# A decoder layer on eight cores: the per-layer gate's weight slabs cast in block 0's own gate stage

## The chip, the cores and the metric

The kernel runs on the 8 cores of one Trainium2 chip, each core on one of the 8 sequences of the batch, with a copy of all weights. Nothing is exchanged between cores. The metric is the device time of the slowest core in microseconds (us), as a median over runs.

## The reference

One layer; x is (8, 2048, 1024), p is (1, 8, 2048, 256), all float32:

```python
h = rms_norm(x, g_mix)
z = h @ w_in + b_in                       # u_a, u_b, gate_a, gate_b
y_a = s5_mixer(u_a, ...)                  # diagonal complex scan, gelu, GLU
y_b = rglru_mixer(u_b, ...)               # conv of width 4, gated linear scan
x = x + (gate_a * (y_a @ w_a_out) + gate_b * (y_b @ w_b_out)) @ w_o
h2 = rms_norm(x, g_ffn)
x = x + (silu(h2 @ w_ffn_gate) * (h2 @ w_ffn_up)) @ w_ffn_down
gate_p = sigmoid(rms_norm(x, g_ple_gate) @ w_ple_gate + b_ple_gate)
e = rms_norm(p @ w_ple, g_ple)
x = x + gate_p * e
return rms_norm(x, g_final)
```

The per-layer gate of the title is `gate_p`; its weight `w_ple_gate` is 1024 x 1024.

## The kernel before, in words

A core's 2048 tokens go in 4 blocks of 512. Each block runs through the mixers, the merge, the output projection (`wo`), the feed-forward (`ff` up, `dn` down), the per-layer embedding (`pe`) and the per-layer gate (`pg`). The order is written out by hand: `OPENING` lists block 0's mixers, `BESIDE` says which steps of block b+1 stand beside which step of block b, and `order()` makes one list of steps of both. Each engine walks this one list and does its own part of every step, in order, with semaphores between the engines. So whatever an engine waits for holds back all that it has later in the list.

**Weights.** They lie in HBM as float32 in 64 entries of 128 x 2048 (`wall_d`, 1 MB each). SBUF has 9 slots of 128 x 2048 bf16 (512 KB each), and `slab_table` lists every slab that the steps need, in the order of use; a slab takes the slot that comes free first. Only a DMA issued from POOL turns float32 into bf16. There are three ways for an entry:

- cast and written back: in block 0 POOL casts it from `wall_d` into its slot (`issue`, line 757), and SP writes the slot to the bf16 copy `w_bf` in HBM (line 740); from block 1 on SP fetches it from there (`fetch`, line 667). `copied` holds these.
- cast twice (`LATER`, every second slab of the feed-forward's up part): the write-back is left to block 1.
- `AHEAD`: POOL copies it from `wall_d` to `w_bf`, HBM to HBM, during the opening (line 789), one entry at each of eleven steps of block 0: eight `ri`, two `k6` and one `sym`. SP then fetches it in block 0 too. Before the change these are the second half of `dn` (6), `E_PL` (the embedding's weight) and the four of the per-layer gate, `E_PG` to `E_PG + 3`.

A slab's cast stands at step `min(free + 4, max(used - 1, free))` of the list, where `free` is the step that last reads the slot's former slab and `used` the one that first reads the new one; a fetch stands at `free`; a write-back at `max(used - 4, begun + 4)`. Each first waits for its slot (`slot_free`): for TensorE's last matmul on the former slab, and, where that slab was written back, for the landing of the write-back (`dcopy`). SP and POOL are in order here as elsewhere.

**POOL** has other work in its list: the roots of the norms (lines 762 and 764, two small steps behind ScalarE's sum of squares, ahead of VectorE's scaling), block 0's cast of the scan's output to bf16 (line 817), and the product of the skip weights with the S5 input (`sya`, line 829), which VectorE adds at line 1532 and ScalarE then puts through gelu (`syb`, line 1190).

**The gate stage** (`pg`, lines 1065 to 1083): for each of 4 token tiles two halves of 8 matmuls of 128 x 512 and one for the bias. The first half of tile 0 reads slab 0 and, from its fifth matmul on, slab 1; the second half reads slabs 2 and 3 in the same way, so that all four must be there within 4 us. Around it stand the norm (`nq`, `ns`, `nt`), `px` (VectorE, line 1606, which empties the bank), and block 2's first steps (`xq`, `xs`, `xt`, `ua`).

Of the kernel before, what the change touches and what calls it, by code (L numbers as in the profile page):

```python
# [34 lines left out]
E_UA, E_UB, E_GA, E_PA, E_GB, E_PB, E_WO, E_FF, E_DN, E_PL, E_PG, E_GL, NENT = 0, 2, 6, 10, 12, 16, 20, 24, 46, 58, 59, 63, 64  # L35
# [2 lines left out]

HALF_COLS = ((0, 1), (2,))
LATER = tuple(range(E_FF + 1, E_DN, 2))  # L40
AHEAD = tuple(range(E_DN + 6, E_DN + 12)) + (E_PL,) + tuple(range(E_PG, E_PG + 4))


OPENING = (
# [330 lines left out]
def build_nc():  # L375
# [52 lines left out]
    for key, n in slab_of.items():  # L428
        entry = slabs[n][0]
        if entry in LATER and key[1] == 0:  # L430
            only_cast.append(n)
        elif entry >= 0 and entry not in copy_of and entry not in AHEAD:
            copies[slot_at[n]] += 1
# [21 lines left out]
    with ExitStack() as es:  # L455
# [95 lines left out]
        def S(i):  # L551
            return stmp[:, i * 512:(i + 1) * 512]
# [7 lines left out]
        def blk(buf, k):  # L560
            return buf[:, k * TB:(k + 1) * TB]
# [4 lines left out]
        def lru_buf(b, m, q):  # L566

            lent = hm[(b + 1) % 2][:].bitcast(F32)
            if m % 2 == 0:
                return lent[:, q * 512:(q + 1) * 512]  # L570
            return lent[:, 1536:2048] if q == 0 else F(1 + q)
# [32 lines left out]
        def v3(ap):  # L604
            return ap.rearrange("q (i c) -> q i c", c=NCH)
# [7 lines left out]
        def u_groups(f):  # L613

            return U[:, (f // 2) * 1024:(f // 2 + 1) * 1024].rearrange("q (i g c) -> q i g c", g=2, c=NCH)[:, :, f % 2, :]
# [4 lines left out]
        def fill_of(group):  # L620
            _, _, last, k, _ = at[group]
            return filled[last], k + 1

        def drain_of(group):
            _, _, last, k, _ = at[group]
            return drained[last], k + 1
# [19 lines left out]
        def slot_free(e, n):  # L646

            end = slab_end[before[n]]
            if isinstance(end, int):
                e.wait_ge(dn_pe, end)  # L650
            else:
                e.wait_ge(*fill_of(end))
            if before[n] in copied:
                e.wait_ge(dcopy[slot_at[n]], 16 * copy_of[copied[before[n]]][1])

        @block.sync
        def sp(e):
            def fetch(n):

                entry, size = slabs[n]  # L660
                slot_free(e, n)
                if entry in AHEAD:
                    e.wait_ge(dahead, 16 * len(AHEAD))
                else:
# [85 lines left out]
        def pool(e):  # L750
            def issue(n):

                if n >= NSLOT:
                    slot_free(e, n)
                entry, size = slabs[n]
                src = wall_d[entry] if entry >= 0 else p_d[-1 - entry]
                e.dma_start(out=slots[slot_at[n]][:, 0:size], in_=src[:, 0:size]).then_inc(dcast[slot_at[n]], 16)  # L757

            def root(ready, c):

                e.wait_ge(*ready)
                e.tensor_scalar(out=rcol[:, c:c + 1], in0=stat[:, c:c + 1], scalar1=1.0 / D, scalar2=EPS, op0=ALU.mult, op1=ALU.add).then_inc(root_p, 1)  # L762
                e.wait_ge(root_p, 2 * roots[steps[n]] + 1)
                e.tensor_tensor(out=rcol[:, c:c + 1], in0=rcol[:, c:c + 1], in1=half_col, op=ALU.pow).then_inc(root_p, 1)  # L764

            for n, (kind, b, i, j) in enumerate(steps):
# [17 lines left out]
                elif kind == "xs" and b == 0 and i == 3:  # L784
                    for k in range(3, NSLOT):
                        issue(k)
                elif b == 0 and (kind in ("ri", "k6") or kind == "sym" and i == 0):
                    for entry in AHEAD[i if kind == "ri" else 8 + i if kind == "k6" else 10:][:1]:
                        e.dma_start(out=wb_d[entry][:, 0:SLOT], in_=wall_d[entry]).then_inc(dahead, 16)
                elif kind == "glm" and b == 1 and i == 0:  # L790
                    e.wait_ge(*fill_of(("zt", 1, 3)))
                    e.dma_start(out=bpg[:], in_=bpg_d).then_inc(dbpg, 16)
                elif kind == "xq":
                    if b == 0 and i == 0:
                        e.wait_ge(set_v, SET_V["init"])
                    root((xq_a, 4 * b + i + 1), i)
                elif kind == "nq":
                    root((nq_a, 8 * b + 4 * i + j + 1), 4 + 4 * i + j)
                elif kind == "pq":
                    root((pq_a, 4 * b + i + 1), 12 + i)  # L800
                elif kind == "fq" and b == NB - 1 and i == 3:
                    v0 = 2 * roots[steps[n]]
                    e.wait_ge(fq_a, 4 * b + i + 1)
                    e.tensor_scalar(out=stat[:, 19:20], in0=stat[:, 19:20], scalar1=1.0 / D, scalar2=EPS, op0=ALU.mult, op1=ALU.add).then_inc(root_p, 1)
                    e.wait_ge(fq_a, 4 * b + i + 2)
                    e.wait_ge(root_p, v0 + 1)
                    e.tensor_scalar(out=rcol[:, 19:20], in0=stat[:, 20:21], scalar1=1.0 / D, scalar2=stat[:, 19:20], op0=ALU.mult, op1=ALU.add).then_inc(root_p, 1)
                    e.wait_ge(root_p, v0 + 2)
                    e.tensor_tensor(out=rcol[:, 19:20], in0=rcol[:, 19:20], in1=half_col, op=ALU.pow).then_inc(root_p, 1)
                elif kind == "fq":  # L810
                    root((fq_a, 4 * b + i + 1), 16 + i)
                elif kind == "le" and b == 0:
                    v0 = 8 * i
                    for k in range(2):
                        m = 2 * i + k
                        e.wait_ge(lru_v, v0 + 5 + k)
                        e.tensor_copy(out=blk(A3, m), in_=lru_buf(b, m, 2)).then_inc(a3_done, 1)
                elif kind == "sya":
                    if b > 1:
                        e.wait_ge(du_r[i // 2], 128 * (b - 1))  # L820
                    else:
                        for q in range(4):
                            e.wait_ge(*drain_of(("ut", b, q)))
                    e.wait_ge(s5_v, 21 * (2 * b + i // 2 + 1) if b > 0 else 42)
                    if b == 0 and i >= 2:
                        e.wait_ge(gout_a, i - 1)
                    if i == 0 and b == 0:
                        e.wait_ge(dset, 16 * 3)
                    e.tensor_tensor(out=v3(S(2 * (i % 2))), in0=u_groups(i), in1=dtab[:, 16 * (i // 2):16 * (i // 2) + 16].rearrange("q (i g) -> q i g", g=2)[:, :, i % 2:i % 2 + 1].broadcast_to([128, 8, NCH]),
                                    op=ALU.mult).then_inc(ud_p, 1)  # L830
# [883 lines left out]
```

## Time and profile before

| | us |
|---|---|
| median of 3 runs | 1104.94 |
| lowest of 3 runs | 1104.79 |
| the profiled execution, its own time | 1102.95 |
| span of its slowest core (core 5), from the first to the last instruction | 1101.4 |
| spans of its eight cores | 1096.7 to 1101.4 |

The page and the views of the trace come from one execution, of its slowest core; times in them count from that core's first instruction. Block 0's opening runs to about 197 us, its feed-forward to 380 us, its gate stage from 390 to 409 us. A row of a timeline has the start, the duration, the engine, the line and operation, the tiles, the number of instructions, and in brackets the idle time of the engine before it with what ended it. The engines of the rows are PE (TensorE), DVE (VectorE), ACT (ScalarE), POOL (GpSimd) and SP (SyncE); the last only issues DMAs here.

### The profile page before, as it was taken

What the parts mean: (1) busy time and instruction counts of PE and PEld (TensorE: products, weight loads), DVE (VectorE), ACT (ScalarE), POOL (GpSimd) and SP (SyncE); (2) the same over time, 40 slices, a digit from 0 to 9 for tenths busy, and PEclk for the clock granted to TensorE, in tenths of its full rate; (3) what the DMA queues carried; (4) which work ended last, traced back from release to release, by engine and by line L of the source; (5) the groups of instructions that cost most, each with busy time, mean ns of one, the idle gap of its engine ahead of it and who ended that gap; (6) DMA issues with size and microseconds to landing.
All of it is one profiled execution on the core that took longest, in us unless ns stands there. A gap on an engine that the chain in (4) does not pass through costs nothing.

```text
span 1101.4 us, 18751 instructions; the slowest of 8 cores (1096.7 to 1101.4 us)
## 1 busy us (share of the span) xinstructions
PE 991.8 (90%) x6016; PEld 483.9 (44%) x6016; DVE 653.2 (59%) x988; ACT 524.8 (48%) x754; POOL 145.4 (13%) x278
## 2 busy tenths in 40 slices
PE   1737959998998989999999999999999999999995
PEld 1224424553443444456444444464444444644442
DVE  4798876526785674856685556647865563411145
ACT  3465664336656463246676552256773432311124
POOL 5110322211111220020011110010000110100011
PEclk9866969999999999999999999999999999999998
DMA  9999899999997629759985649745444477455431
GB/s 203 217 186 169 131 135 241 250 194 226 192 178 230 200 101 285 224 121 235 230 236 154 201 133 276 262 118 189 137 132 146 152 228 249 134 193 154 115 106 77
DMA packets 75839, 202.07 MB, mean 183 GB/s; under 512 B 24416, under 2 KB 26592, under 8 KB 75744
## 3 DMA queue, kind: packets, MB, share of 16 engines
q1 hardware_dynamic: 63216, 159.21, 45.2%
q0 software_dynamic: 11952, 40.80, 25.0%
q8 instruction: 52, 0.85, 0.3%
q10 hardware_dynamic: 576, 0.85, 0.3%
q14 instruction: 43, 0.35, 0.1%
HBM read 203.62 MB, written 43.78 MB: 225 GB/s over the span
## 4 chain that ended last, share of the span: by engine, by line
PE 71%; DVE 10%; issue 8%; ACT 7%; DMA 2%; POOL 1%; DVEq 0%; SPq 0%; ACTq 0%; POOLq 0%
PE ps L858 40%; PE ps L1040 7%; PE ps L1050 5%; PE ps L1013 5%; PE ps L1078 4%; PE ps L1025 4%; PE ps L865 2%; DMA x_res<-x 2%; DVE lcx L1444 2%; PE ps L1062 1%; PE ps L970 1%; ACT hm L1092 1%; PE ps L965 1%; ACT L1092 1%; PE ps L890 1%
## 5 line engine op out<-in xcount | busy, mean ns | idle before, releaser
L858 PE MATMUL ps<-h,slot 128*128 128x512 bf16 x1216 | 269.0, 379 | 0.1
L858 PE MATMUL ps<-hm,slot 128*128 128x512 bf16 x896 | 224.6, 402 | 13.9 <-ACT hm L1092 4.6
L858 PEld LDWEIGHTS ps<-h,slot 128*128 128x128 bf16 x1216 | 118.4, 98 | 142.4 <-issue 1.7
L858 PEld LDWEIGHTS ps<-hm,slot 128*128 128x128 bf16 x896 | 90.1, 102 | 130.6 <-issue 38.6
L1580 DVE TENSOR_TENSOR hid<-ftmp,ps 128x512 bf16<-128x512 f32 x88 | 59.0, 683 | 131.3 <-ACT ftmp L1092 68.7
L1092 ACT ACTIVATE hid<-ps,hcol 128x512 f32<-128x512 f32 x58 | 39.7, 687 | 101.9 <-PE ps L858 101.8
L1040 PE MATMUL ps<-slot,hid 128*128 128x512 bf16 x384 | 87.5, 384 | 0.0
L1092 ACT ACTIVATE ftmp<-ps 128x512 f32<-128x512 f32 x88 | 51.2, 596 | 63.7 <-PE ps L858 55.7
L1444 DVE SCALAR_TENSOR_TENSOR lcx<-a2r,colp_sb,lcx 128x512 f32<-128x512 bf16 (+1 forms) x96 | 74.5, 776 | 10.3
L762 POOL TENSOR_SCALAR rcol<-stat 128x1 f32<-128x1 f32 x79 | 21.9, 277 | 382.1 <-ACT hid L1220 138.5
L1050 PE MATMUL ps<-slot,hid 128*128 128x512 bf16 x320 | 72.3, 379 | 0.0
L757 POOL DMA_DIRECT2D slot<-wall x64 | 35.6, 559 | 270.8 <-PE ps L858 200.4
L1092 ACT ACTIVATE hm<-ps,hcol 128x512 f32<-128x512 f32 x48 | 31.5, 685 | 75.5 <-PE ps L890 44.7
L1557 DVE SCALAR_TENSOR_TENSOR hid<-hid,ps 128x512 f32<-128x512 f32 x48 | 32.6, 684 | 57.0 <-PE ps L858 56.8
L1078 PE MATMUL ps<-slot,h 128*128 128x512 bf16 x256 | 60.5, 379 | 1.5 <-DVE ftmp L1606 1.1
L858 PE MATMUL ps<-A,slot 128*128 128x512 bf16 x256 | 59.5, 379 | 0.0
L1013 PE MATMUL ps<-slot,hid 128*128 128x512 bf16 x256 | 57.5, 379 | 0.9 <-DVE hid L1551 0.5
L1040 PEld LDWEIGHTS ps<-slot,hid 128*128 128x128 bf16 x384 | 37.6, 99 | 45.4 <-issue 2.3
L1220 ACT ACTIVATE hid<-x_res 128x1024 bf16<-128x1024 f32 x32 | 33.7, 1054 | 43.4 <-DVE x_res L1564 25.9
L1585 DVE TENSOR_TENSOR x_res<-x_res,ps 128x512 f32<-128x512 f32 x32 | 21.9, 685 | 48.2 <-PE ps L1050 48.2
L1576 DVE SCALAR_TENSOR_TENSOR xnf<-x_res,rcol,gB 128x1024 bf16<-128x1024 f32 x32 | 41.0, 1281 | 15.5 <-POOL rcol L764 15.5
L858 PE MATMUL ps<-w,slot 128*128 128x512 bf16 x192 | 47.0, 379 | 1.0 <-ACT w L1092 1.0
(204 smaller groups left out, 1371.8 us busy)
## 6 DMA issues: line engine op xcount, KB each, us to landing
slot<-w_bf SPq DMA_DIRECT2D x185, 512.0 KB, 5.1
slot<-wall POOLq DMA_DIRECT2D x63, 512.0 KB, 14.7
w_bf<-slot SPq DMA_DIRECT2D x52, 512.0 KB, 10.8
x_res<-x SPq DMA_DIRECT2D x16, 512.0 KB, 10.7
out<-x_res SPq DMA_DIRECT2D x15, 512.0 KB, 7.3
w_bf<-wall POOLq DMA_DIRECT2D x11, 512.0 KB, 20.2
stmp<-x SPq DMA_DIRECT2D x10, 512.0 KB, 6.0
gB<-gains SPq DMA_DIRECT2D x8, 512.0 KB, 10.1
```

What stands on the lines that cost most here:

```text
L757: e.dma_start(out=slots[slot_at[n]][:, 0:size], in_=src[:, 0:size]).then_inc(dcast[slot_at[n]], 16)
L858: mm = e.matmul(bank, lhsT=w[:, c0 + k * step:c0 + k * step + 128], rhs=rhs(k), start=(k == 0), stop=(k == kt - 1))
L1013: mm = e.matmul(bank[:, hf * 512:(hf + 1) * 512], lhsT=blk(hid, k)[:, i * 128:(i + 1) * 128], rhs=w[:, (k % 4) * 512:(k % 4 + 1) * 512], s ...
L1025: mm = e.matmul(bank[:, i * 256:(i + 1) * 256], lhsT=w[:, q * 1024 + k * 128:q * 1024 + (k + 1) * 128], rhs=blk(h2, k)[:, i * 256:(i + 1) ...
L1040: mm = e.matmul(bank, lhsT=blk(hid, k)[:, tt * 128:(tt + 1) * 128], rhs=w[:, (k % 4) * 512:(k % 4 + 1) * 512], start=(k == 0), stop=False)
L1050: mm = e.matmul(bank, lhsT=blk(hid, k)[:, j * 128:(j + 1) * 128], rhs=w[:, (k % 4) * 512:(k % 4 + 1) * 512], start=False, stop=(k == 21))
L1078: e.matmul(half, lhsT=blk(h2, k)[:, i * 128:(i + 1) * 128], rhs=w[:, (k % 4) * 512:(k % 4 + 1) * 512], start=(k == 0), stop=False)
L1092: e.activation(out=out, in_=in_, func=func, **kw).then_inc(drained_by(group), 1)
L1220: e.activation(out=gate_tmp(0).bitcast(BF16), in_=xr_tile(j), func=AF.Square, accum_out=stat[:, w:w + 1]).then_inc(nq_a, 1)
L1444: e.scalar_tensor_tensor(out=acc if k < 3 else xcb[i % 2], in0=ub[:, k:k + TB], scalar=col(C_CONVW + 8 * k + i), in1=acc, op0=ALU.mult, op ...
L1576: e.scalar_tensor_tensor(out=xnf[:, (j % 2) * D:(j % 2 + 1) * D], in0=xr_tile(j), scalar=rcol[:, w:w + 1], in1=gB[:], op0=ALU.mult, op1=AL ...
L1580: e.tensor_tensor(out=blk(hid, i), in0=F(i % 2), in1=bank_of(("fu", b, i)), op=ALU.mult).then_inc(drained_by(("fu", b, i)), 1)
```

## The change

The four entries of the per-layer gate leave `AHEAD`, which has seven entries then. They become slabs that are cast and written back in block 0. The condition on the copies' steps becomes `ri` alone, the first seven:

```diff
-AHEAD = tuple(range(E_DN + 6, E_DN + 12)) + (E_PL,) + tuple(range(E_PG, E_PG + 4))
+AHEAD = tuple(range(E_DN + 6, E_DN + 12)) + (E_PL,)
...
-                elif b == 0 and (kind in ("ri", "k6") or kind == "sym" and i == 0):
+                elif b == 0 and kind == "ri" and i < len(AHEAD):
                     for entry in AHEAD[i if kind == "ri" else 8 + i if kind == "k6" else 10:][:1]:
                         e.dma_start(out=wb_d[entry][:, 0:SLOT], in_=wall_d[entry]).then_inc(dahead, 16)
```

The slots stay as they were. A fetch of an `AHEAD` entry waits for all copies, seven now instead of eleven. By the rules above the four casts come to stand, in POOL's part of the list, at `xt` 0 of block 2, `pa` 2, and (two) `nq` 0 of the gate's norm; the fetches stood, in SP's part, at `dnm` 1 and 2 of the second half and at `pe` 3. The four write-backs stand at `nq` 2. TensorE, VectorE and ScalarE keep their order.

POOL in block 0's opening, before, from the casts of the second `le` (lines 817) to the products of the last `sya`; `w_bf<-wall` is a copy from HBM to HBM, `slot<-wall` a cast into a slot:

```order
40 L817 CAST A<-hm 128x512
41 L817 CAST A<-ftmp 128x512
42 L789 DMA w_bf<-wall 128x2048 x2
43 L757 DMA slot<-wall 128x2048
44 L829 TENSOR_TENSOR stmp<-w,dtab 128x512
45 L757 DMA slot<-wall 128x2048
46 L789 DMA w_bf<-wall 128x2048
47 L829 TENSOR_TENSOR stmp<-w,dtab 128x512
48 L789 DMA w_bf<-wall 128x2048
49 L757 DMA slot<-wall 128x2048
50 L829 TENSOR_TENSOR stmp<-w,dtab 128x512 x2
```

The same place in the changed kernel:

```order
38 L817 CAST A<-hm 128x512
39 L817 CAST A<-ftmp 128x512
40 L789 DMA w_bf<-wall 128x2048
41 L757 DMA slot<-wall 128x2048
42 L829 TENSOR_TENSOR stmp<-w,dtab 128x512
43 L757 DMA slot<-wall 128x2048
44 L829 TENSOR_TENSOR stmp<-w,dtab 128x512
45 L757 DMA slot<-wall 128x2048
46 L829 TENSOR_TENSOR stmp<-w,dtab 128x512 x2
```

Three copies are gone here, two of them from ahead of the second product; the fourth that goes stood ahead of these rows.

POOL from the load of the gate's bias (`bpg`) to the gate's norm, in the changed kernel; the pairs of lines 762 and 764 are roots, in the order `pq` 2, `xq` 1, `xq` 2, `pq` 3, `nq` 0, `nq` 1:

```order
81 L792 DMA bpg_sb<-bpg 128x512
82 L757 DMA slot<-wall 128x2048
83 L762 TENSOR_SCALAR rcol<-stat 128x1
84 L764 TENSOR_TENSOR rcol<-rcol,cst 128x1
85 L762 TENSOR_SCALAR rcol<-stat 128x1
86 L764 TENSOR_TENSOR rcol<-rcol,cst 128x1
87 L757 DMA slot<-wall 128x2048
...
94 L757 DMA slot<-wall 128x2048 x2
95 L762 TENSOR_SCALAR rcol<-stat 128x1
96 L764 TENSOR_TENSOR rcol<-rcol,cst 128x1
```

Before, this stretch has the load of the bias and the root pairs, and no other DMA. The last two casts stand behind the root of `nq` 0 and ahead of that of `nq` 1.

SP at the end of block 0, as a piece of the difference; `stmp<-x` is block 2's input, `slot<-w_bf` a fetch, `w_bf<-slot` a write-back:

```order
 L667 DMA slot<-w_bf 128x2048 x2
-L688 DMA stmp<-x 128x1024
-L667 DMA slot<-w_bf 128x2048 x2
-L688 DMA stmp<-x 128x1024
-L667 DMA slot<-w_bf 128x2048 x10
+L688 DMA stmp<-x 128x1024 x2
+L667 DMA slot<-w_bf 128x2048 x3
+L740 DMA w_bf<-slot 128x2048 x4
+L667 DMA slot<-w_bf 128x2048 x5
```

Four fetches are gone, and four write-backs stand between three fetches of block 1 and the next five.

## Rows read from the trace of the kernel before

**Rows 1.** The page, chain that ended last: share of the span by engine.

```profile
PE 71%; DVE 10%; issue 8%; ACT 7%; DMA 2%; POOL 1%; DVEq 0%; SPq 0%; ACTq 0%; POOLq 0%
```

**Rows 2.** Waits of PE, 110 to 420 us: total, times, longest; the first two of 21.

```profile
PE ps L935 <- ACT h L1092: 8.1, 1, 8.1
PE ps L890 <- DVE lcx L1444: 3.8, 1, 3.8
```

**Rows 3.** Busy time in two stretches; the last three columns: granted clock, DMA share, GB/s.

```profile
200.00:340.00 140.00, 128.66 (x858) 64.24 (x856) 84.75 (x152) 75.45 (x106) 19.90 (x37) 0.98 1.00 206
...
380.00:412.00 32.00, 28.28 (x171) 14.03 (x170) 22.98 (x22) 19.44 (x27) 9.49 (x18) 1.00 0.34 125
```

**Rows 4.** Timeline of PE, 385 to 412 us: the gate's halves.

```profile
390.78 1.89 PE L1078 MATMUL ps<-slot,h 128*128 128x512 bf16 x8 [0.17 <-issue]
...
393.16 1.89 PE L1078 MATMUL ps<-slot,h 128*128 128x512 bf16 x8
...
405.48 1.89 PE L1078 MATMUL ps<-slot,h 128*128 128x512 bf16 x8 [1.10 <-DVE ftmp L1606]
```

**Rows 5.** Line 667 (SP's fetches), 381 to 383 us.

```profile
L667 SPq DMA_DIRECT2D slot<-w_bf x2: 322/324/325, 381.3 to 381.8; - x2
...
DMA to landing us min/median/max: 5.2/5.6/6.0
```

**Rows 6.** Timeline of POOL, 133 to 143 us.

```profile
136.64 1.16 POOL L789 DMA_DIRECT2D w_bf<-wall  x2
...
139.94 0.53 POOL L789 DMA_DIRECT2D w_bf<-wall  x1
140.48 1.06 POOL L829 TENSOR_TENSOR stmp<-w,dtab 128x512 f32<-128x512 bf16 x1
```

**Rows 7.** Timeline of DVE, 130 to 168 us.

```profile
137.27 4.83 DVE L1444 SCALAR_TENSOR_TENSOR lcx<-a2r,colp_sb,lcx 128x512 f32<-128x512 bf16 x3
```

**Rows 8.** The page, costliest groups: count, then busy us, mean ns of one.

```profile
L1444 DVE SCALAR_TENSOR_TENSOR lcx<-a2r,colp_sb,lcx 128x512 f32<-128x512 bf16 (+1 forms) x96 | 74.5, 776 | 10.3
```

**Rows 9.** Timeline of POOL, 385 to 396 us: the roots of nq 0 and nq 1.

```profile
385.96 0.19 POOL L762 TENSOR_SCALAR rcol<-stat 128x1 f32<-128x1 f32 x1 [3.38 <-ACT hid L1220]
386.30 0.55 POOL L764 TENSOR_TENSOR rcol<-rcol,cst 128x1 f32<-128x1 f32 x1
387.31 0.97 POOL L762 TENSOR_SCALAR rcol<-stat 128x1 f32<-128x1 f32 x1 [0.46 <-ACT hid L1220]
388.43 1.40 POOL L764 TENSOR_TENSOR rcol<-rcol,cst 128x1 f32<-128x1 f32 x1
```

**Rows 10.** Line 757 (POOL's casts), 111 to 112 us.

```profile
L757 POOL DMA_DIRECT2D slot<-wall x1: 539/539/539, 111.5 to 111.5; - x1
...
DMA to landing us min/median/max: 6.7/6.7/6.7
```

**Rows 11.** Line 757, 494 to 496 us.

```profile
L757 POOL DMA_DIRECT2D slot<-wall x2: 535/580/625, 494.5 to 495.1; - x2
...
DMA to landing us min/median/max: 9.6/11.0/12.4
```

**Rows 12.** Line 667, 390 to 392 us.

```profile
L667 SPq DMA_DIRECT2D slot<-w_bf x3: 319/320/324, 390.7 to 391.7; - x3
...
DMA to landing us min/median/max: 3.4/4.3/5.4
```

**Rows 13.** Timeline of PE, 333 to 351 us.

```profile
338.36 0.38 PE L890 MATMUL ps<-lcx,wi_sb 128*128 128x512 bf16 x1 [2.55 <-DVE hid L1580]
338.59 5.30 PE L1040 MATMUL ps<-slot,hid 128*128 128x512 bf16 x16
```

**Rows 14.** Line 740 (SP's write-backs), 344 to 347 us.

```profile
DMA to landing us min/median/max: 6.8/7.8/8.3
```

**Rows 15.** Timeline of DVE, 385 to 393 us.

```profile
391.14 0.68 DVE L1585 TENSOR_TENSOR x_res<-x_res,ps 128x512 f32<-128x512 f32 x1
```

**Rows 16.** Timeline of DVE, 109 to 118 us.

```profile
113.57 1.28 DVE L1462 TENSOR_TENSOR_SCAN hm<-hm,carry_lru 128x512 f32<-128x512 f32 x1
```

## The prediction

> **What bounds the kernel now.** I read the chain that ended last first: TensorE holds 71% of it and DMA 2% [rows 1]. Next, who TensorE waits for from 110 to 420 us, the stretch that holds every step the change touches. The longest are 8.1 us for ScalarE and 3.8 us for VectorE [rows 2]; of the 21 rows of that view none names a DMA. Then the stages: the DMA engines are 1.00 busy from 200 to 340 us and 0.34 from 380 to 412 us [rows 3]. So up to 340 us they are full and yet late for nobody, and block 0's per-layer gate, at 390 us, stands in a stretch where they have room. There TensorE runs almost without a gap: the first half of `pg` 0 starts at 390.78, its second half at 393.16, and the next idle time is 1.10 us at 405.48 [rows 4].
>
> The four slabs must be in their slots by these times. Eight matmuls take 1.89 us with the last one's drain [rows 4], and 1.73 without it, so slab 0 is read from 390.78, slab 1 from 391.6, slab 2 from 393.16, slab 3 from 394.0. Now they come as bf16 from `w_bf`, the last two issued by SP at 381.3 and 381.8 and landed 5.2 and 6.0 us later [rows 5]: at 386.5 and 387.8, over 6 us early.
>
> **The change, part by part.**
>
> Removed in the opening: four HBM-to-HBM copies, three of them in the five microseconds from 136.64 on: one of the two issued there, that of 139.94, and one behind it. On POOL each costs 0.53 to 0.58 us of issue [rows 6]. Two stand before the second multiply of line 829 (140.48), so that one comes 1.1 us earlier. What is late there is VectorE: its three steps of line 1444 took 4.83 us together [rows 7], where 776 ns each is the mean of all 96 [rows 8], 2.5 us more than 3 x 0.776 = 2.3. Two multiplies of POOL, 1.06 us each, fall inside these 4.83 us, so I read the excess as VectorE held up by them. Moved forward they are still inside. ScalarE's next step waits for VectorE's sum behind it, and TensorE for ScalarE (the 8.1 us above), so what VectorE gains goes on to TensorE. Ends: 0 (the multiplies still cover the three steps) and -1.1 us (the whole shift). I take -0.3: the three steps begin at 137.27, and with the multiplies at 137.8 and 139.4, held twice for 1.06 us, they end at 137.3 + 2.3 + 2.1 = 141.7 instead of 142.1.
>
> The DMA engines lose four copies of 1 MB read and 0.5 MB written, in a full stretch. Since no wait of TensorE names a DMA, I cost it at 0. Were such a wait hidden in a row that names another engine, the gain could be 1 or 2 us.
>
> Moved: the load. Slabs 0 and 1 are issued by POOL behind the end of their predecessors' matmuls, as SP did, at about 373.5 and 379.6; their casts have 17 and 12 us, and I cost them at 0. POOL's roots of `xq` and `pq` behind them are held for 0.5 us of issue at 379.6; the root there already stands until VectorE is through, so 0.
>
> Slabs 2 and 3 are what matters. SP issued them once `pe` 3 was done, at 381.3; POOL does it behind the root of `nq` 0, in its own order. That root ends at 386.85 (386.30 + 0.55) [rows 9], so the casts are issued at 386.9 and 387.4: 5.6 us later than now, with 6.3 and 6.6 us left until TensorE reads them. How long a cast lands after its issue: the shortest of a whole slab in a quiet moment is 6.7 us, at 111.5 [rows 10]; two issued in a row, with three fetches and a write-back shortly ahead of them, took 9.6 and 12.4 [rows 11]. Here three fetches of block 1 follow them at 390.7 to 391.7, where they land in 3.4 to 5.4 us today [rows 12], and now share the DMA engines with the casts. By the first row slab 3 lands at 394.1, 0.1 us late; by the second at 399.8, 5.8 us late. Below nothing it can't go: the fetches of today are in time already. The pair is the nearer row, since two casts and three fetches meet here as well, but the fetches come 3 us behind and not ahead, so I take 8.5 and 11.0 us: slab 2 at 395.4, slab 3 at 398.4. TensorE waits 2.2 us for slab 2, runs four matmuls (0.9 us), waits 2.1 us for slab 3: 4.4 us in all.
>
> The clock: behind a wait of 2.55 us at 338.36, sixteen matmuls took 5.30 us [rows 13] instead of 2 x 1.73 with a drain of 0.16, 3.6 us: 1.7 us more. The waits here are of that size; I take 1.2, ends 0 and 1.7.
>
> Does anything give these 5.6 us back? ScalarE reads `pg` 1's bank only when TensorE has filled it, and the next square, root and norm of block 2 stand behind it on ScalarE, POOL and VectorE, up to TensorE's wait at 405.48. All of that shifts by as much. So nothing.
>
> POOL's two issues also push the root of `nq` 1, 387.31, by 1.1 us at most. That root already took 0.97 and 1.40 us for its two steps instead of 0.19 and 0.55 [rows 9], beside VectorE, so I expect 0.4 us; the transposes that need it come at 392.7, where there is over 0.8 us in hand. Cost 0, up to 0.5 if all of it shows.
>
> The write-backs: SP now waits for each landing and then issues four, between the fetches of 390.7 and those behind `pg` 3. SP has nothing else to do from 391.7 to 409.7. Four write-backs in a row took 6.8 to 8.3 us [rows 14], so the last, issued at about 398.5, lands by 407, before the fetch that waits for it. Cost 0; if that cover were gone, block 1's first slabs would be late by the difference.
>
> Sum: -0.3 + 4.4 + 1.2 = +5.3 us. Against the profiled execution, 1102.95 us (span 1101.4), that gives 1108.3. The median of the runs shown, 1104.94, is 2.0 above the profiled one, and a changed kernel's runs should be too: 1104.94 + 5.3 = 1110.2 us, within 2%, which is about what a measurement of this kernel can tell from no change.
>
> **Rivals.**
>
> Hidden after all, not slower. The DMA engines stand at 0.34 in this stretch, so the casts may run as the quiet one did: slab 2 at 393.6, slab 3 between 394.1 and 395. The stall is then 0.1 to 1 us without loss of clock, and the opening's 0.3 to 1.1 us outweighs it: 1104.0 to 1105.5. It decides as soon as slab 3 lands within 7 us of its issue. For it: the empty DMA engines from 387.8 to 390.7. Against it: two casts in a row have been that quick nowhere in the rows. The Trainium skill, "DMA: Bandwidth & Descriptors", Anatomy of one DMA, puts such a DMA at 2.0 us and its bytes over 436 GB/s; an estimate from it is 4.4 us for the 1 MB that is read, which would hide both; the 6.7 us of the quiet cast disagrees, and the measurement decides.
>
> Starved casts, much slower. VectorE is busy 23.0 of the 32 us here [rows 3], and after the root of `nq` 0 it works through to the end of a step at 391.14 + 0.68 = 391.8 [rows 15]. If POOL can't set a cast going while VectorE works, both start at 391.8, and with 6.7 us and about 3 us behind it slab 3 lands at 401.5: 7.5 us of stall and 1.7 of clock, +8.9 net, 1113.8; with the fetches against it 1117. Against it: the cast of 111.5 was issued while VectorE ran two-input steps one after the other, one of them at 113.57 [rows 16], and was the quick one. The Trainium skill, "SBUF — State Buffer", SBUF: two separate sides, says that a DMA issued from POOL can't get its descriptors written while VectorE runs an operation in a two-port mode; under Who interferes with whom it leaves two-input operations out of this. By that rule the steps here, all with two inputs, starve nothing, and the row at 111.5 agrees.
>
> Faster by the opening. Four copies fewer in a full stretch and a POOL that is through sooner give back 2 us or more, and the casts are nearly in time: 1102 to 1104. Against it: no wait for a DMA.
>
> That the change does not do what it says is excluded: the order shows the four copies gone and the four casts and write-backs there.
>
> **How the numbers follow.** Stall of 2.5 to 7.5 us with its clock, as worked out: 0.62, 1107 to 1113. Hidden: 0.17. Starved or worse: 0.13. Faster by the opening: 0.06. The rest 0.02. The likeliest gives 1110.2. The range reaches down to the hidden case and up into the starved one: 1104 to 1116 leaves out some 0.17. No case comes near 2% (22 us) on either side: faster 0.01, same 0.97, slower 0.02.
>
> **What would show it.** Right: TensorE idle twice inside `pg` 0's second half, a DMA of `slot<-wall` named as the releaser, 3 to 6 us together; casts issued at about 387 (or as much earlier as the opening gains) landing after 8 to 12 us; the matmuls behind it slow at a lower granted clock; nothing late in block 1. Wrong: no idle time there (hidden), casts landing 14 us or more after issue (starved), a wait of `mg` 1 for a slab (the write-backs do show), or the span up to 390 us shorter by more than 1.1 us (the opening matters more than I say).

## The result and the profile after

The changed kernel's median is 1112.85 us (3 runs, 1111.47 to 1113.43), against 1104.94 before: +7.9 us, ratio 1.007 with a 95% interval of 1.0041 to 1.0099, so 4.5 to 10.9 us slower and within 2%. It was forecast as 1110.2, between 1104 and 1116. The ratio and its interval, here and in the table below, leave out runs in a slower state, such as one of the three before, which took 1203.56 us. The profiled execution, 1113.43 us, is the slowest of its three, where the profiled one before was under the median; so the rows below divide up more than the 7.9 us.

Spans and granted clock of four of its cores; the page and the views below are of core 2 unless another is named:

```profile
core 2: 1111.9 us, clock 0.960
core 3: 1101.4 us, clock 0.963
core 4: 1108.7 us, clock 0.963
...
core 7: 1099.0 us, clock 0.968
```

The eight spans lie between 1099.0 and 1111.9, where they were within 4.7 us of each other before. So something came in that strikes some cores and not others.

TensorE's waits from 110 to 420 us (total, times, longest), which answer to [rows 2]:

```profile
PE ps L935 <- ACT h L1092: 10.3, 1, 10.3
...
PE ps L1078 <- DMA slot<-wall: 3.1, 2, 2.9
...
PE ps L865 <- DVE hid L1590: 2.3, 1, 2.3
```

The second row shown is new: a gate slab's cast is waited for, as no DMA was before. The third has a DMA behind it too, as will be seen. The first lies in the opening; it reads 8.1 in [rows 2], but between the cores it goes from 8.1 to 10.3 before and from 8.2 to 10.3 here.

One row of TensorE's timeline of before that was not shown, from its core 5, the last part of the feed-forward (line 1050):

```profile
380.15 4.48 PE L1050 MATMUL ps<-slot,hid 128*128 128x512 bf16 x20
```

The same step and what follows it in the changed kernel, with the gate's halves, which answer to [rows 4]:

```profile
382.13 4.48 PE L1050 MATMUL ps<-slot,hid 128*128 128x512 bf16 x20
388.86 0.81 PE L865 MATMUL ps<-ident_bf,lcx 128*128 128x128 bf16 x8 [2.25 <-DVE hid L1590]
389.46 4.49 PE L1050 MATMUL ps<-slot,hid 128*128 128x512 bf16 x13
...
396.07 1.89 PE L1078 MATMUL ps<-slot,h 128*128 128x512 bf16 x8 [0.17 <-issue]
...
398.92 1.02 PE L1078 MATMUL ps<-slot,h 128*128 128x512 bf16 x4 [0.29 <-DMA slot<-wall]
402.79 1.86 PE L1078 MATMUL ps<-slot,h 128*128 128x512 bf16 x4 [2.85 <-DMA slot<-wall]
...
415.88 1.89 PE L1078 MATMUL ps<-slot,h 128*128 128x512 bf16 x8 [1.10 <-DVE ftmp L1606]
```

These rows divide the 10.5 us between the two slowest cores (1111.9 and 1101.4):

- up to the row of 382.13: 2.0 us (380.15 before). This row starts anywhere from 375.4 to 380.2 us on the cores before and from 376.3 to 382.1 here, so this part can't be put down to the change;
- from there to the gate's first matmul: 13.94 us instead of 390.78 - 380.15 = 10.63, so 3.3 us;
- from it to the row behind the wait for line 1606, "the gate's stretch" below: 415.88 - 396.07 = 19.81 us instead of 14.70 [rows 4], so 5.1 us;
- behind it: 1111.9 - 415.88 = 696.0 instead of 1101.4 - 405.48 = 695.9. Nothing.

**The gate's stretch.** The two waits are 0.29 + 2.85 = 3.1 us. The casts of slabs 2 and 3 were issued right behind the root of `nq` 0, as forecast. Line 757 on core 2 and, below, on core 3:

```profile
L757 POOL DMA_DIRECT2D slot<-wall x2: 535/568/602, 391.5 to 392.2; - x2
...
  PE ps L1078: 3.1, 2
...
DMA to landing us min/median/max: 7.2/8.9/10.5
```

```profile
L757 POOL DMA_DIRECT2D slot<-wall x2: 535/568/602, 385.6 to 386.2; - x2
...
  PE ps L1078: 1.0, 1
...
DMA to landing us min/median/max: 5.6/6.6/7.6
```

Slab 2 took 7.2 us and slab 3 10.5 on core 2, 5.6 and 7.6 on core 3; over the eight cores slab 3 took 7.6 to 11.3. Of the rest, 2.0 us, some 0.3 is drain: the end of the last matmul ahead of a wait, which the next matmul would have covered (core 3's eight, cut in two by its wait, took 1.03 + 1.02 us instead of 1.89). The other 1.6 is the clock. It shows most on core 0, whose only wait is 4.14 us, ended at 395.27 (windows of core 0; the last three columns are granted clock, DMA share, GB/s):

```profile
388.00:392.00 4.00, 3.13 (x20) 1.45 (x19) 2.56 (x4) 2.38 (x5) 1.80 (x4) 1.00 1.06 145
392.00:396.00 4.00, 0.73 (x2) 0.28 (x3) 0.77 (x1) 0.00 (x0) 0.00 (x0) 0.74 0.98 213
396.00:400.00 4.00, 4.00 (x17) 1.96 (x16) 1.23 (x1) 1.94 (x2) 0.00 (x0) 0.50 0.99 398
```

The granted clock fell while TensorE waited (0.95 from 393 to 394 us, 0.50 from 394 to 395), to the lower of its two levels, 1.2 GHz; it was still 0.50 from 396 to 400 and 1.00 from 401. The stretch is 21.7 us, 7.0 more than 14.7: 4.1 are the wait, 0.2 the drain and 2.7 the clock.

**Ahead of the gate.** The 3.3 us begin at ScalarE, at the input of block 2 (a row of ScalarE's timeline, and line 688 of SP):

```profile
384.13 1.06 ACT L1146 ACTIVATE lcx<-stmp 128x1024 bf16<-128x1024 f32 x1 [3.86 <-DMA stmp<-x]
```

```profile
L688 SPq DMA_DIRECT2D stmp<-x x1: 332/332/332, 375.2 to 375.2; - x1
...
  ACT lcx L1146: 3.9, 1
...
DMA to landing us min/median/max: 8.7/8.7/8.7
```

The load of `x` was issued 0.6 us ahead of slab 0's cast (375.82) and took 8.7 us. VectorE's step behind it came late, TensorE waited 2.25 us for that one, and its thirteen matmuls then took 4.49 us, at a granted clock of 0.50 from 390 to 392 us, where before the same thirteen took 2.97. Core 4 has the same, with 4.39 us; core 0 waits 0.4 and five cores not at all. Before, four cores waited 0.2 to 1.2 us here.

### The profile page after: what moved, and what is told of

Same layout as the page of the kernel before. It is cut to its first block, busy times and chain, and to the rows that moved or that the text cites. A ratio compares the mean times of both kernels' runs of the same rounds, so it can differ in the third digit from the quotient of the medians.

```text
span 1111.9 us, 18755 instructions; the slowest of 8 cores (1099.0 to 1111.9 us)
## 1 busy us (share of the span) xinstructions
PE 993.7 (89%) x6016; PEld 484.3 (44%) x6016; DVE 653.2 (59%) x988; ACT 524.7 (47%) x754; POOL 145.4 (13%) x278
## 4 chain that ended last, share of the span: by engine, by line
PE 70%; DVE 10%; issue 8%; ACT 7%; DMA 3%; POOL 1%; DVEq 0%; SPq 0%; ACTq 0%; POOLq 0%
PE ps L858 39%; PE ps L1040 6%; PE ps L1050 5%; PE ps L1013 5%; PE ps L1078 4%; PE ps L1025 4%; DVE lcx L1444 2%; DMA x_res<-x 2%; PE ps L865 2%; PE ps L1062 1%; DMA slot<-wall 1%; PE ps L970 1%; ACT hm L1092 1%; PE ps L965 1%; ACT L1092 1%
## 5 line engine op out<-in xcount | busy, mean ns | idle before, releaser
L858 PE MATMUL ps<-hm,slot 128*128 128x512 bf16 x896 | 222.0, 399 | 13.9 <-ACT hm L1092 4.6
L1040 PE MATMUL ps<-slot,hid 128*128 128x512 bf16 x384 | 88.3, 387 | 0.0
L1444 DVE SCALAR_TENSOR_TENSOR lcx<-a2r,colp_sb,lcx 128x512 f32<-128x512 bf16 (+1 forms) x96 | 74.7, 778 | 10.2
L757 POOL DMA_DIRECT2D slot<-wall x68 | 37.9, 560 | 279.1 <-PE ps L858 218.1
L1050 PE MATMUL ps<-slot,hid 128*128 128x512 bf16 x320 | 73.8, 385 | 0.0
L1013 PE MATMUL ps<-slot,hid 128*128 128x512 bf16 x256 | 57.5, 379 | 1.0 <-DVE hid L1551 0.7
## 6 DMA issues: line engine op xcount, KB each, us to landing
w_bf<-slot SPq DMA_DIRECT2D x56, 512.0 KB, 10.7
```

Source lines behind the costliest of these rows:

```text
L858: mm = e.matmul(bank, lhsT=w[:, c0 + k * step:c0 + k * step + 128], rhs=rhs(k), start=(k == 0), stop=(k == kt - 1))
L1013: mm = e.matmul(bank[:, hf * 512:(hf + 1) * 512], lhsT=blk(hid, k)[:, i * 128:(i + 1) * 128], rhs=w[:, (k % 4) * 512:(k % 4 + 1) * 512], s ...
L1040: mm = e.matmul(bank, lhsT=blk(hid, k)[:, tt * 128:(tt + 1) * 128], rhs=w[:, (k % 4) * 512:(k % 4 + 1) * 512], start=(k == 0), stop=False)
L1050: mm = e.matmul(bank, lhsT=blk(hid, k)[:, j * 128:(j + 1) * 128], rhs=w[:, (k % 4) * 512:(k % 4 + 1) * 512], start=False, stop=(k == 21))
L1444: e.scalar_tensor_tensor(out=acc if k < 3 else xcb[i % 2], in0=ub[:, k:k + TB], scalar=col(C_CONVW + 8 * k + i), in1=acc, op0=ALU.mult, op ...
```

## Experiments

**Theories.** A, of the prediction: the pair of slabs 2 and 3 is issued too late, behind `nq` 0's root; the rest of the change costs nothing. Against it: the casts of slabs 0 and 1 or the opening (the first four runs), and the write-backs (theory H). What makes slab 3's cast long on some cores came up later: the three fetches of block 1 behind it (G) or the pair itself (I). Each ratio is to the kernel before, timed beside it. "The gate's stage" in the expectations is VectorE's, from the first scaling of `nq` 0 (line 1576) to the first of line 1606, 9.53 us before. The table has TensorE's gate stretch as defined above, from each core's timeline (14.7 us on all eight before; 0.2 is added where the record of its first matmul is missing), and slab 3's time from issue to landing:

| kernel | ratio (95% interval) | gate's stretch, cores 0 to 7, us | slab 3, cores 0 to 7, us |
|---|---|---|---|
| the change | 1.007 (1.0041 to 1.0099) | 21.7 19.3 19.8 15.8 19.7 15.9 21.8 16.1 | 10.8 9.4 10.5 7.6 10.5 7.7 11.3 7.9 |
| e1_early | 1.0008 (0.9996 to 1.0021) | 14.7 on seven, 15.0 | 10.1 to 13.2, 0.2 late on one core |
| e2_cast23 | 1.0067 (1.0051 to 1.0084) | 15.9 21.8 15.2 22.2 15.9 22.2 16.1 22.3 | 7.7 11.0 7.0 11.9 7.7 11.9 7.9 11.7 |
| e3_cast01 | 0.9997 (0.9984 to 1.0011) | 14.7 on all | a fetch |
| e4_opening | 0.999 (0.9975 to 1.0005) | 14.7 on all | a fetch |
| e5_late_fetch | 1.005 (1.0035 to 1.0065) | 19.4 21.7 21.7 21.5 21.6 19.6 22.3 20.9 | 9.6 11.2 11.1 10.5 11.0 10.2 11.7 11.1 |
| e6_no_writeback | 1.0065 (1.005 to 1.008) | 20.0 15.9 16.1 22.1 15.2 19.6 15.4 19.9 | 10.4 7.7 7.9 11.1 7.0 10.2 7.2 10.3 |
| e8_held | 0.9999 (0.9983 to 1.0015) | 16.8 15.2 15.3 16.5 15.3 15.5 15.9 19.4 | 8.6 7.0 7.1 8.3 7.1 7.3 7.7 9.6 |
| e9_one_late | 1.000 (0.9982 to 1.0018) | 14.9 15.8 14.7 14.9 15.3 15.4 15.3 14.7 | 7.3 8.2 6.9 7.3 7.7 7.8 7.7 7.1 |
| e10_held_full | 1.0013 (1.0003 to 1.0022) | 15.3 18.8 17.4 21.5 15.7 16.4 15.6 16.2 | 7.1 8.9 9.2 10.7 7.5 8.2 7.4 8.0 |

**The pair cast early.** The changed kernel with the two late casts at the step that frees their slots:

```diff
-            begun[n] = min(free + 4, max(used[n] - 1, free))
+            begun[n] = free if E_PG + 2 <= slabs[n][0] < E_GL else min(free + 4, max(used[n] - 1, free))
```

> The casts of slabs 2 and 3 stand at pe 3 in POOL's list, not behind the root of nq 0, so they are issued at about 381 us, 5.5 us sooner. Theory A (the gate's stall is only the late issue of this pair): slab 3 lands by 394 even if it takes 11 to 13 us, the time from the gate's first norm to px 0, 9.5 us before and 10.7 to 15.4 in the changed kernel, falls to 9.5 to 10.5 on every core, and the total to within 0 to 4 us of the kernel before. Rival B (the casts are slow because four of them share the DMA engines with block 2's input loads and block 1's fetches, so that an earlier issue only makes the others late): the pair takes 14 us or more, or the input of block 2's tiles lands later, and the time gained before px 0 is lost between the feed-forward's last product and the first norm (49.4 to 50.3 us before, up to 53.7 in the changed kernel); the total stays 5 us or more above the kernel before.

The gate's cost is gone, and with it the time, though these casts took 10.1 to 13.2 us. What stays is the input's lateness, here on core 3 (line 688), and 0.6 to 2.3 us on three other cores:

```profile
L688 SPq DMA_DIRECT2D stmp<-x x2: 332/332/333, 376.1 to 383.7; - x2
...
  ACT lcx L1146: 2.8, 1
...
DMA to landing us min/median/max: 7.7/8.0/8.3
```

Something new is there too. POOL now issues the two casts, 1.14 us, ahead of the root of `pq` 3, and VectorE waits for that root: the first row is core 2 of e1_early, the second core 3 of the changed kernel.

```profile
383.16 1.28 DVE L1590 SCALAR_TENSOR_TENSOR hid<-ps,rcol,gC 128x1024 f32<-128x1024 f32 x1 [1.82 <-POOL rcol L764]
...
381.50 1.28 DVE L1590 SCALAR_TENSOR_TENSOR hid<-ps,rcol,gC 128x1024 f32<-128x1024 f32 x1 [0.75 <-POOL rcol L764]
```

TensorE's stretch ahead of the gate, 10.6 us in the changed kernel on a core whose input is in time, is 11.7 on the six cores here that show no more than this; with one cast moved (e9_one_late) it is 11.15.

**The pair alone, and the other pair alone.** The kernel before, with two of the four slabs left in `AHEAD`:

```diff
-AHEAD = tuple(range(E_DN + 6, E_DN + 12)) + (E_PL,) + tuple(range(E_PG, E_PG + 4))
+AHEAD = tuple(range(E_DN + 6, E_DN + 12)) + (E_PL, E_PG, E_PG + 1)        # e2_cast23
+AHEAD = tuple(range(E_DN + 6, E_DN + 12)) + (E_PL, E_PG + 2, E_PG + 3)    # e3_cast01
```

> Slabs 0 and 1 are copied ahead and fetched as before the change; slabs 2 and 3 alone are cast in the gate stage and written back. Theory A: the stall in the gate stays as it was, 1 to 6 us between the first norm and px 0, and the wait for block 2's input that cores 2 and 4 showed (3.5 us between the feed-forward's last product and the first norm) is gone, so that this stretch is at most 50.3 us on all cores. Total 1 to 7 us above the kernel before. Rival C (the casts of slabs 0 and 1 ahead of the pair are what makes the pair late): the stall is under 1 us too.

> Slabs 2 and 3 are copied ahead and fetched as before the change; slabs 0 and 1 alone are cast and written back. Theory A: no stall inside the gate on any core (9.5 us from the first norm to px 0), while one or more of the eight cores still wait 2 to 4 us for block 2's input, behind slab 0's cast; total 0 to 4 us above the kernel before, from the slowest core alone. Rival D (that wait is chance and not the casts): the stretch up to the first norm stays at 50.3 us or less on all cores and the total is that of the kernel before.

Slabs 2 and 3 alone bring the whole cost. Core 3 of e2_cast23, TensorE's timeline:

```profile
395.23 1.02 PE L1078 MATMUL ps<-slot,h 128*128 128x512 bf16 x4 [0.90 <-DMA slot<-wall]
400.47 1.87 PE L1078 MATMUL ps<-slot,h 128*128 128x512 bf16 x4 [4.22 <-DMA slot<-wall]
```

Slabs 0 and 1 alone cost at most 1.2 us by the interval; three cores waited 0.6 to 2.5 us for the input, and four waited before.

**The opening alone.** The changed kernel with the gate reading another weight's entries, so that the four copies are gone and no cast takes their place:

```diff
-                add(("pg", b, q), E_PG + q, 2048, ("pg", b, 3))
+                add(("pg", b, q), E_PB + q, 2048, ("pg", b, 3))
```

> The opening's part alone: the four copies are left out of the opening, and the gate's slabs are fetched from w_bf at the places of the kernel before; they are the slabs of w_b_out, which block 0 has written there, so the gate multiplies by other weights. Prediction's step: 0.3 us gained (0 to 1.1) between the casts of the second scan and TensorE's work behind them. Rival E (the DMA engines' load in the opening costs time that no wait shows): 2 us or more faster than the kernel before. Rival F (nothing): within 0.2 us in every stretch, the total that of the kernel before.

Between -2.8 and +0.6 us, so the four copies cost 2.8 us at most. One of its cores waited 2.0 us for block 2's input, with no cast near it. In the changed kernel itself, core 2, POOL's timeline, and VectorE's for the last row:

```profile
136.06 0.65 POOL L789 DMA_DIRECT2D w_bf<-wall  x1
136.69 0.54 POOL L757 DMA_DIRECT2D slot<-wall  x1
137.24 1.07 POOL L829 TENSOR_TENSOR stmp<-w,dtab 128x512 f32<-128x512 bf16 x1
...
138.84 1.42 POOL L829 TENSOR_TENSOR stmp<-w,dtab 128x512 f32<-128x512 bf16 x1
```

```profile
136.69 4.99 DVE L1444 SCALAR_TENSOR_TENSOR lcx<-a2r,colp_sb,lcx 128x512 f32<-128x512 bf16 x3
```

The second product did move up, to 2.2 us behind the start of VectorE's three steps, from 3.2 [rows 6, 7]. The three steps still took 4.99 us (4.83 before): both products still lie inside them.

**Fetches later.** The changed kernel with the three fetches of block 1 (`ga`, `pa`, `gb`) at the step `pg` 0 3:

```diff
-            fetch_at.setdefault(free, []).append(n)
+            late = list(slab_of)[n] in (("ga", 1, 0), ("pa", 1, 0), ("gb", 1, 0))
+            fetch_at.setdefault(steps.index(("pg", 0, 3, 0)) if late else free, []).append(n)
```

> The changed kernel, with block 1's first three fetches (ga, pa, gb) moved behind the last tile of the gate; the casts and write-backs stay. In the changed kernel slab 3 landed 7.6 to 7.9 us after its issue on three cores and 9.4 to 11.3 on five. Theory G (the fetches slow the casts, on the own core or on another): slab 3 lands within 8 us on all cores, the time from the gate's first norm to px 0 is at most 11 us everywhere (9.5 before the change, 10.7 to 15.4 behind it), and the total comes to 1 to 4 us above the kernel before. Rival H (the write-backs do): as in the changed kernel, 10 to 11 us on some cores, total 5 to 9 us above. Rival I (two casts in a row are that slow by themselves): the same as H here.

This changed two things. SP, no longer held by the fetches' slots, issued the write-backs of slabs 0 and 1 earlier, and those met the pair: slab 3 took 9.6 us or more on all eight cores. So it decided nothing between H and G.

**No write-backs.** The changed kernel with the gate's slabs cast in block 0 and never written back; the gates of blocks 1 to 3 read the slabs of `w_b_out` in their place:

```diff
+                add(("pg", b, q), E_PB + q if b else E_PG + q, 2048, ("pg", b, 3))
...
+        if (entry in LATER or E_PG <= entry < E_GL) and key[1] == 0:
             only_cast.append(n)
...
+        elif entry >= 0 and entry not in copy_of and entry not in AHEAD and not E_PG <= entry < E_GL:
```

> The changed kernel without the four write-backs; the gates of blocks 1 to 3 fetch the slabs of w_b_out from w_bf and so multiply by other weights, with the same instructions. Theory G (the fetches): slab 3 still lands 9 to 11 us after its issue on some cores, the gate stage up to 15 us there. Rival H (the write-backs): within 8 us on all cores, the gate stage at most 11 us, total 1 to 4 us above the kernel before. Rival I: as in the changed kernel.

H falls: 1.0065 without any write-back. A repeat of this kernel with the edit of e5_late_fetch on top was meant to take the fetches away as well:

> Both at once: no write-backs (blocks 1 to 3 multiply by the slabs of w_b_out in the gate) and block 1's first three fetches behind the gate, so that in the gate stage the pair of casts has the DMA engines to itself, but for block 2's input. Theories G and H: slab 2 lands within 6.5 us and slab 3 within 8 us on all cores, the gate stage is 9.9 to 11 us, total 0.5 to 3 us above the kernel before: what is left is the late issue by itself. Rival I (two casts in a row are that slow by themselves, whatever lies beside them): slab 3 lands 9 to 11 us after its issue on some cores and the gate stage still comes to 14 or 15 us there.

It did not do so: with no write-back ahead of them, SP issued the fetches some 3.4 us behind slab 3's cast, as in the changed kernel. It measured 1.0064 (1.0046 to 1.0082), the same kernel in effect, and slab 3 at 7.2 to 11.7 us.

**The fetches held.** So a wait was put ahead of those three fetches, in the kernel without write-backs (e8_held), and then in the whole changed kernel (e10_held_full), where it holds the write-backs too. Lines 757 and 1078 are 759 and 1080 there:

```diff
+                if list(slab_of)[n] in (("ga", 1, 0), ("pa", 1, 0), ("gb", 1, 0)):
+                    e.wait_ge(*fill_of(("pg", 0, 1)))
                 e.dma_start(out=slots[slot_at[n]][:, 0:size], in_=wb_d[entry][:, 0:size]).then_inc(dfetch[slot_at[n]], 16)
```

> The changed kernel without its four write-backs, as before (blocks 1 to 3 multiply by other weights in their gate, the same work), and in addition SP holds its three fetches of block 1 until TensorE has filled the first bank of pg 0 1, so that no transfer of this core is issued from the last cast to the use of its slab. Open is why slab 3's cast takes 7 to 8 us on some cores and 10 to 12 on others. If the three fetches behind it slow it (theory G): 8 us or less on all eight cores, the gate's stage (first norm to the first px) 9.9 to 11 us on all, and the slowest core's time within 0.3% of the kernel before or up to 1 us above. If it is the pair itself beside the pair of the neighbouring core (theory I): 9.5 us or more still on at least three cores and 7 to 8 on others, the stage at 14 to 15.5 us there, and the ratio again 1.005 to 1.008. The fetches are then 3 to 8 us late for block 1's first slabs, which begin to be read some 20 us later, so they cost nothing by either theory.

> The whole changed kernel, write-backs included, with one addition: SP holds its three fetches of block 1 until TensorE has filled the first bank of pg 0 1, and so also the four write-backs behind them. If the three fetches are what made slab 3's cast late and the cast itself is only 0.6 to 1.5 us late without them (theory G, as in the run without write-backs): slab 3 lands 7 to 9 us after its issue, the gate's stage is 10 to 12 us (one core perhaps 13.5), and the ratio is 0.998 to 1.002; the write-backs, now at about 405 us, meet the fetches behind pg 3 and block 1's first slabs have 10 us in hand, so they cost nothing. If the late pair costs as such (theory I): 1.004 to 1.008. If the write-backs, moved behind the hold, make the slots' next slabs late: TensorE waits for slabs in block 1's merge, 1 us or more, and the ratio is above 1.002 with a gate's stage of 10 to 12 us.

Most of the cost went, though in the whole kernel 0.3 to 2.4 us are left: 0.9999 and 1.0013, where all kernels with the late pair and the fetches stand at 1.0064 and above (e5_late_fetch, with write-backs beside it, at 1.005). Slab 3 is at 8.6 us or less on seven cores of the first and on five of the second. Of that G is right. But the two are not down to the 8 us on all cores that G asked for: core 7 of e8_held had 9.6, core 3 of e10_held_full 10.7. That core, TensorE's timeline:

```profile
396.06 1.02 PE L1080 MATMUL ps<-slot,h 128*128 128x512 bf16 x4 [1.78 <-DMA slot<-wall]
399.23 1.86 PE L1080 MATMUL ps<-slot,h 128*128 128x512 bf16 x4 [2.14 <-DMA slot<-wall]
```

Its pair was under way from 387.8 to 399.1. Of its windows the one in which nothing else of the core's was, and below it the same of core 0 of that execution, whose pair was issued at 386.2 and 386.8 and landed after 5.1 and 7.1 us:

```profile
392.00:396.00 4.00, 2.28 (x17) 1.16 (x15) 2.57 (x4) 2.40 (x5) 1.80 (x4) 1.00 0.97 143
```

```profile
388.00:392.00 4.00, 3.62 (x23) 1.83 (x23) 3.42 (x5) 2.75 (x4) 1.87 (x3) 1.00 1.01 198
```

The DMA engines of both are full, yet on core 0 they move 198 GB/s and on core 3 143. The queue of POOL's DMAs has these packets, MB and share of 16 engines in the same windows, core 0's first:

```profile
q0 software_dynamic: 207, 0.78, 100.8%
```

```profile
q0 software_dynamic: 162, 0.57, 97.0%
```

That is 4 x 16 x 1.008 / 207 = 0.31 us for a packet of the one and 0.38 of the other. So on such a core each packet takes longer, also with none of the core's own transfers beside it.

A slow pair can start late as well. In e2_cast23 the even cores are quick and the odd ones slow. The first two rows are core 4, up to two and up to four microseconds behind the issue of its pair; the other two are core 5:

```profile
384.28:386.28 2.00, 1.40 (x12) 0.63 (x10) 1.85 (x2) 1.26 (x3) 1.78 (x5) 1.00 0.39 33
386.28:388.28 2.00, 1.83 (x14) 0.78 (x12) 2.00 (x3) 1.60 (x2) 1.05 (x1) 1.00 0.95 193
```

```profile
385.53:387.53 2.00, 1.40 (x12) 0.63 (x10) 1.85 (x2) 1.27 (x3) 1.78 (x5) 1.00 0.00 0
387.53:389.53 2.00, 1.83 (x14) 0.78 (x12) 2.00 (x3) 1.60 (x2) 1.05 (x1) 1.00 0.61 96
```

TensorE, VectorE, ScalarE and POOL were busy for the same time to within 0.01 us, and the fetches were not issued before 389.48. Core 5's DMA engines were idle in the first two of these microseconds. So neither the work of the core's engines nor its fetches make the difference here, which all cores show: 193 to 197 GB/s in the second two microseconds on the even cores, 33 to 104 on the odd ones. The fetches can only have added what came later. What is left may lie outside the core, with the transfers of its neighbour for one. That was not tried, and the traces can't show it, as each core's times have a start of their own.

**One slab late.** The changed kernel with slab 2's cast early and slab 3's where the change puts it:

```diff
+            begun[n] = free if slabs[n][0] == E_PG + 2 else min(free + 4, max(used[n] - 1, free))
```

> The whole changed kernel, with only slab 2's cast at the step that frees its slot (some 10 us earlier); slab 3's stays behind the root of nq 0, alone now, some 7.1 us ahead of its use. If the second cast of a pair is slow because it queues behind the first (theory I): slab 3 lands 5 to 7 us after its issue on all cores, TensorE waits for no slab or under 0.5 us, the gate's stage is 9.5 to 10.2 us, and the ratio is 0.999 to 1.002. If the late issue as such or the three fetches behind it are what slows slab 3 (theory G): 8 to 11 us on some cores, a wait of 1 to 4 us for slab 3, the stage 11 to 14 us there, and the ratio 1.002 to 1.006.

Alone, with the three fetches 3.9 us behind it, slab 3's cast took 6.9 to 8.2 us and TensorE waited 0.9 us at most (core 1):

```profile
398.95 1.02 PE L1078 MATMUL ps<-slot,h 128*128 128x512 bf16 x4 [0.91 <-DMA slot<-wall]
```

That lies between what I (5 to 7 us) and G (8 to 11) asked for; the ratio, 1.000, is the one I asked for. So neither the late issue of one cast nor the fetches cost by themselves anything that the total shows: it takes two casts in a row, issued late, and fetches behind them. No version here is measurably faster than the kernel before; e1_early, e3_cast01, e4_opening, e8_held and e9_one_late are level with it.

## Why the prediction was right, and where it was not

**What bounds the kernel.** Right: DMA engines with room at 380 us today, and TensorE without a gap there, so that a late slab shows in full.

**The stall.** The mechanism was right: issue behind the root of `nq` 0, TensorE idle in the second half of `pg` 0 with the cast as releaser (e2_cast23 has it alone, e1_early takes it away). Its size, 4.4 us, was near for the slowest: 1.0 to 4.5 us by core, 3.1 on core 2. Its parts were off. Slab 2 was taken at 8.5 us and took 5.4 to 7.2, so it is waited for 0.3 to 0.5 us on three cores and on five not at all. The sum hangs on slab 3 alone, taken at 11.0; it took 7.6 to 11.3, so the estimate fits the slow cores, and that part is luck, as what makes a core slow was not in the working. The moment of [rows 10] was not quiet either: the DMA share was 0.73 from 111 to 114 us and 0.99 from 114 to 118. What no step had is that the time differs by core, and the metric takes the slowest.

**The clock.** 1.2 us, between 0 and 1.7, is the term that was too small for the slow cores: 2.7 us on core 0 and 1.6 on core 2 (from the second half to the end of the stretch 16.96 us, without the wait of 2.85 in it and a drain of 0.16 13.95, instead of 405.48 - 393.16 = 12.32 [rows 4]). On core 3, where the wait was 0.97, the stretch is 1.14 us longer; the difference is the drain, and the clock stayed at 1.00. The row it was taken from was a wait of 2.55 us that cost 1.7 [rows 13]; core 2's 2.85 cost as much, core 0's 4.14 more. On the four slow cores of e2_cast23 the waits are 4.2 to 5.1 us together, and 2.4 to 3.0, with some 0.3 of drain in them, come on top.

**The casts of slabs 0 and 1, at 0.** In the profiled execution this step failed, in the runs that were timed it held. Both slabs landed in time, and only that was asked for, not whom they hold up: a load of block 2's input beside slab 0's cast took 8.7 us instead of 3.5 to 6.1, and the slowest core lost 3.3 us there. That it was the cast is not shown. In seven executions with this cast and POOL's roots where the change has them (the change, e3_cast01, e5_late_fetch to e8_held, e10_held_full) TensorE's stretch ahead of the gate, 10.6 us, is over 12 on 8 of 56 cores; in three without the cast (the kernel before, e2_cast23, e4_opening) it is 11.6 at most on 24. So with the cast about the stretch is long more often and by more, but not each time. And the time does not rest on it: e2_cast23, without these casts, has the whole cost, 1.0067, and e3_cast01, with them alone, is at most 1.2 us slower than before. The profile's slowest core points at the input; the timed runs point at the gate.

**The opening, at -0.3** (by its own figures, 141.7 instead of 142.1, it would be -0.4). Not seen: the three steps kept their length, which is the upper end given (0). The relief of the DMA engines, at 0: e4_opening bounds it with the opening at 2.8 us of gain.

**Nothing given back, the write-backs and the root of `nq` 1 free.** Right. From the end of the stretch on nothing moved by over 0.1 us. The write-backs took longer than the 6.8 to 8.3 us of [rows 14] (line 740, core 2):

```profile
L740 SPq DMA_DIRECT2D w_bf<-slot x4: 320/374/439, 397.5 to 402.7; - x4
...
DMA to landing us min/median/max: 8.9/10.7/11.6
```

The last landed by 414.3 at the latest, before SP's next fetch at 420.14. The root of `nq` 1 ended 3.9 us behind the start of that of `nq` 0, as before. An issue of POOL's is not free everywhere, though: ahead of the root of `pq` 3 each cost 0.5 us (e1_early, e9_one_late).

**The sum.** +5.3 forecast, +7.9 measured (4.5 to 10.9). The gate's part alone is 1.1 to 7.1 us by core, 4.1 on average, by the table. The forecast stands for a core with a wait of 4.4 us; on a slow core the gate's part is 7.0 to 7.6 us (cores 0 and 6 of the change, four of e2_cast23), and the slowest of eight is taken. That fits the median's being above the forecast; which core set the time in the runs that have no trace is not shown.

**The rivals.** Hidden: true on three cores to within 1.4 us of stretch (slab 3 at 7.6 to 7.9 us), but five cores were late, and they set the time. An estimate after the Trainium skill, "DMA: Bandwidth & Descriptors", Anatomy of one DMA, was 4.4 us for such a cast; core 3, a quick one, has 5.6 and 7.6 us, so the trace disagrees. Starved: no; on core 2 VectorE was at work without a gap from 391.7 to 396.7 us, and slab 2, issued at 391.55, landed at 398.8, 7.2 us later, where this rival gives 6.7 us from the end of VectorE's work. Faster by the opening: no.

## What to carry to other kernels

Ask of a moved load not only when it lands but what stands beside it on both sides: on some cores the second of two casts in a row, with other transfers 3 us behind it, took up to 11.9 us, where one alone took 8.2 at most. An input load took up to 9.3 us in the changed kernel, and 6.9 at most in the kernels that have no cast beside it. Where a load's time differs by core, the slowest core's is the price, so look at all cores and not at one, and hold what the slowest core of one execution shows against the timed runs of a kernel without it. A pair moved to 6 us ahead of its use was mended by moving one of the two earlier, and nearly by holding back the transfers behind it; taking away the write-backs did nothing. Moving both earlier mended it too, but put their issues ahead of a root that VectorE waits for, 0.5 us each.

## What the runs showed of the hardware that was not expected

A DMA share of 1.0 does not tell how fast a transfer runs: with the same two casts under way and nothing else of the core's own, the engines of two cores were 0.97 and 1.01 busy and moved 143 and 198 GB/s. With the same kernel and the same work on its engines, a pair of casts had 33 GB/s in the first two microseconds behind its issue and 193 in the next on one core, 0 and 96 on its neighbour (e2_cast23, cores 4 and 5). In the changed kernel, and in e2_cast23 and e6_no_writeback, just one core of each pair of neighbours (0 and 1, 2 and 3, and so on) had slab 3 at 10 us or more, apart from a 9.4 beside the 10.8; in e7_quiet this holds for three of the four pairs. Which of the two it was changed from kernel to kernel, and why stays open.

The granted clock fell to 0.50 inside a wait of 4.14 us and was still there from 396 to 400 us, with TensorE at work again; it was at 1.00 throughout where the wait was 0.97 us.
